# A two-layer mixer step: both key heads' values in column halves, three searches moved between stages

### What is the reference?

```python
def dsa_block(q, qi, w, qpos, k_all, v_all, ki_all, topk):
    sc = jnp.einsum('bthd,bsd->bths', qi.astype(f32), ki_all.astype(f32))
    sc = jnp.einsum('bths,bth->bts', jax.nn.relu(sc), w.astype(f32))
    sc = jnp.where(admissible[None], sc, -jnp.inf)
    vals, idx = lax.top_k(sc, topk)
    ...
    logits = jnp.einsum('bthgd,btshd->bthgs', qg, kg).astype(f32) * (HEAD_DIM ** -0.5)
    logits = jnp.where(valid[:, :, None, None, :], logits, -jnp.inf)
    p = jax.nn.softmax(logits, axis=-1).astype(vg.dtype)
    o = jnp.einsum('bthgs,btshd->bthgd', p, vg)

def mixer_layer(...):
    proj = jnp.einsum('btd,dn->btn', rms_norm(x, norm_g), w_in)
    ya = sparse_attention(...) * jax.nn.silu(ag)
    s_hgrn_new, ob = chunked_scan(gla_chunk, ...)
    s_ret_new, oc = chunked_scan(ret_chunk, ...)
    ...
    out = x + jnp.einsum('btm,md->btd', jnp.concatenate([ya, yb, yc], -1), w_out)
```

### What does the change do?

One values matmul of 65 columns (64 values and a column of constants that gave the sum of the probabilities) over 512 probabilities becomes, for both key heads together, four matmuls of 64 columns over 256 probabilities: those of key head 0 write partitions 0 to 63 of the bank, those of key head 1 partitions 64 to 127. The sums of probabilities are now added up over the key blocks in `psum`, one key head on DVE and the other on POOL, and brought to queries by eight matmuls of one column. The steps alternate between the key heads. The searches of blocks 2, 5 and 7 of both layers run inside the recurrent half, spread over blocks 3 and later: scores on PE in banks that are free between uses, counts on ACT in fixed places of a block, halvings on POOL, the mask stored in DRAM and loaded by the attention half. The weights of layer 1 are split in single pieces, four per block. The rotary table is loaded and scaled block by block. The loops of the recurrent half are unrolled; `yt`, `xr` and `oT` have one buffer instead of two, `pt` four instead of three; order, wishes and costs of `plan()` have new values.

```diff
+FINDS = (((2, 3), (5, 7), (7, 12)), ((2, 3), (5, 7), (7, 12)))
+FIND_SLOTS = ("early", "turned", "turned", "parts", "gates", "gates", "square", "input", "input", "keys")
+ORDER_0 = [2, 1, 5, 0, 6, 7, 10, 12, 16, 11, 15, 14, 13, 3, 9, 8, 4]
+ORDER_1 = [2, 1, 5, 0, 6, 7, 10, 12, 16, 11, 15, 14, 13, 3, 9, 8, 4]
-    BLOCKS = [1, 2, 0, 4, 6, 7, 8, 10, 9, 12, 11, 14, 15, 13, NB, 3, 5]
...
+                def score(t, *hs):
+                    k, i = scored(t)
+                    wd = find_tiles(k)[i][1]
+                    for h in hs:
...
+                        if h in (3, 4, 6, 7):
+                            pe.wait_ge(find_sem["added"], tile_no(k, i, {3: 0, 4: 1, 6: 2, 7: 4}[h]))
+                        mm(bank[:, 0:wd], q, find_keys[:, 0, 0:wd], start=True, stop=False)
+                        mm(bank[:, 0:wd], q, find_keys[:, 1, 0:wd], start=False, stop=True).then_inc(find_sem["scored"], 1)
...
+                def count(t, slot):
+                    for k, i in counts(t, slot):
+                        if i:
+                            act.wait_ge(find_sem["halved"], NIT * k + i)
...
+                        A(find_signs[:, 0:W], find_sc[:, 0:W], ACT.Sign, scale=-1.0, bias=find_value("mid"),
+                          accum_out=find_value("cnta")).then_inc(find_sem["counted"], 1)
...
-                if NB > 2:
+                if NB > 2 and not finds:
                     with pe.Fori(1, NB - 1, 2) as t:
...
+                for t in range(1 if finds else NB - 1, NB):
+                    block_of(t, P, t % 2)
...
-            rope = sb("rope", [P, NBLK, HD])
+            rope = sb("rope", [P, 2, HD])
...
             def steps(j):
-                return [(k0, kw, kv) for kv in range(2) for k0, kw in key_blocks(keys_of(j)[1])]
+                return [(k0, kw, kv) for k0, kw in key_blocks(keys_of(j)[1]) for kv in range(2)]
...
-                    mm(PV[0:HD + 1, 0:4 * T], va[c][0:kw, k0 // P, kv, :], pt[0:kw, (n - 1) % 3, 0:4 * T],
-                       start=(k0 == 0), stop=(k0 + kw == keys_of(j)[1])).then_inc(s["pv_ok"], 1)
+                    half = min(4 * T, 256)
+                    for n0 in range(0, 4 * T, half):
+                        for kv in range(2):
+                            last = mm(PV[kv * HD:(kv + 1) * HD, n0:n0 + half], va[c][0:kw, k0 // P, kv, :],
+                                      probabilities(j, 2 * r + kv)[:, n0:n0 + half], start=(r == 0 and n0 == 0),
+                                      stop=(k0 + kw == keys_of(j)[1] and n0 + half == 4 * T))
+                    last.then_inc(s["pv_ok"], 1)
+
+                def sums(j, _):
...
+                    for h in range(8):
+                        last = mm(out[0:T, h:h + 1], psum[:, j % 2, h // GRP, (h % GRP) * T:(h % GRP + 1) * T], sum_scale[:],
+                                  start=True, stop=True)
...
+                def add_odd(j, r):
...
+                    G.tensor_tensor(total, total, p, ALU.add).then_inc(s["add_ok1"], 1)
...
+                def add_even(j, r):
...
+                    V.tensor_tensor(total, total, p, ALU.add).then_inc(s["add_ok0"], 1)
```

More of the change, by code:

```diff
@@ L104, in rows_in @@
         return xs[l, r0:r0 + T, :] if l else xin[r0:r0 + T, :]
-    BLOCKS = [1, 2, 0, 4, 6, 7, 8, 10, 9, 12, 11, 14, 15, 13, NB, 3, 5]
-    FIRST_SEARCHED = [b for b in BLOCKS if (b == NB and PAST + TS > K_S) or (b < NB and (b + 1) * P > K_P)][:2]
+    BLOCKS = [[min(b, NB) for b in order] for order in (ORDER_0, ORDER_1)]
+    FOUND = [[s for s, _ in finds] for finds in FINDS]
+    FIRST_SEARCHED = [[b for b in BLOCKS[l] if b not in FOUND[l] and ((b == NB and PAST + TS > K_S) or (b < NB and (b + 1) * P > K_P))][0]
+                      for l in range(DEPTH)]
     KEY_PARTS = ((0, 512), (512, SEQ))
@@ new lines, in find_tiles @@
+            def find_tiles(k):
+                W = (finds[k][0] + 1) * P
+                return [(c, min(512, W - c)) for c in range(0, W, 512)]
+            scored_in, counted_in, masked_in, tiles_before = {}, {}, {}, [0]
+            for k, (found, first) in enumerate(finds):
+                for i in range(len(find_tiles(k))):
+                    scored_in[first + i] = (k, i)
+                tiles_before.append(tiles_before[-1] + len(find_tiles(k)))
+                b, at = first + len(find_tiles(k)) - 1, FIND_SLOTS.index("square")
+                for i in range(NIT):
+                    counted_in.setdefault((b, FIND_SLOTS[at]), []).append((k, i))
+                    b, at = (b, at + 1) if at + 1 < len(FIND_SLOTS) else (b + 1, 0)
+                masked_in[b + 1 if at else b] = k
@@ new lines, in scored, with counts, tile_no, find_value @@
+            def scored(t):
+                return scored_in.get(t) if isinstance(t, int) else None
+            def counts(t, slot):
+                return counted_in.get((t, slot), []) if isinstance(t, int) else []
+            def tile_no(k, i, h):
+                return 8 * (tiles_before[k] + i) + h + 1
+            def find_value(n):
+                at = {"rng": 0, "mid": 1, "cnta": 2, "dlt": 3, "lo": 4, "hi": 5, "chi": 6, "need": 7}[n]
+                return find_small[:, 58 + at:59 + at]
@@ L507, in project @@
                             last = mm(out, hTl[:, par, c, 0:T], weights(g, c, wh), start=False, stop=(c == DC - 1))
+                        score(t, *SCORED_AFTER.get((n, c), ()))
                     if g == 0:
@@ L517, in block_of @@
                     project(t, T, par, "bqf")
+                    score(t, 1)
                     if not isinstance(t, int) or t > 0:
@@ L616, in split_weights, with next_high @@
                         A(weights(g, c, wh), stage(i), ACT.Copy, scale=ng[:, c:c + 1]).then_inc(w_hi_ok, 1)
[L618 to L625, removed]
+                def next_high(t, v):
+                    act.wait_ge(next_in, 64 * t - 48 + 16 * v)
+                    if v or t > 1:
+                        act.wait_ge(next_st, 128 * t - 128 + 32 * v)
+                    c, src, hi, _ = next_chunk(t, v)
+                    A(hi, src, ACT.Copy, scale=ng_next[:, c:c + 1]).then_inc(next_hi, 1)
                 def x_squares(t):
@@ L746, in _ @@
                         block_of(t + 1, P, 0)
-                block_of(NB - 1, P, 1)
+                for t in range(1 if finds else NB - 1, NB):
+                    block_of(t, P, t % 2)
                 block_of(NB, TS, 0)
@@ L792, in _ @@
                     pool.sem_clear(used)
+                scale_rope(0)
                 block_of(0, P)
-                if NB > 1:
+                if NB > 1 and not finds:
                     with pool.Fori(1, NB) as t:
                         block_of(t, P)
+                for t in range(1 if finds else NB, NB):
+                    block_of(t, P)
                 block_of(NB, TS)
+                if finds:
+                    pool.wait_ge(find_sem["stored"], 16 * len(finds))
+                for used in find_sem.values():
+                    pool.sem_clear(used)
             @block.vector
@@ L1175, in n_main, with n_pairs, probabilities @@
                 return len(steps(j))
+            def n_pairs(j):
+                return len(key_blocks(keys_of(j)[1]))
+            later_pairs = [(j, r) for j in range(NBLK) for r in range(1, n_pairs(j))]
+            later_of = {pair: q for q, pair in enumerate(later_pairs)}
+            def probabilities(j, i):
+                kw, kv, T = steps(j)[i][1], steps(j)[i][2], queries(j)
+                if i < 2:
+                    return psum[0:kw, j % 2, kv, 0:4 * T]
+                return pt[0:kw, 2 * (later_of[j, i // 2] % 2) + kv, 0:4 * T]
             items = [("w", n, h) for n in range(DC) for h in range(D // PIECE)]
@@ L1289, in plan @@
-                        main.append((j, i))
-                    for kv in range(2):
-                        job("ACT", "out_copy", j, kv, 3.33 * T + 60, j + 0.5 * (kv + 1), ("values", j, (kv + 1) * n // 2 - 1),
-                            *([("out_turn", j - 1, kv)] if j else []))
-                        job("PE", "out_turn", j, kv, 450, j - 0.236 + 0.08 * kv, ("out_copy", j, kv),
-                            *([("normalise", j, 0)] if kv else [("residual", j - 1, 1)] if j else []))
-                        job("DVE", "normalise", j, kv, 620 + 560 * kv, j + 1.08 + 0.08 * kv, ("out_turn", j, kv), ("load_y", j, 0))
+                        r = i // 2
@@ new lines, in plan @@
+                        if r == 0:
+                            free = [("sums", j - 2, 0)] if j >= 2 else []
+                        else:
+                            q = later_of[j, r]
+                            free = [("values",) + later_pairs[q - 2], (f"add{kv}",) + later_pairs[q - 2]] if q >= 2 else []
+                        job("ACT", "exp", j, i, 3.33 * T + 60, wish + 1e-5, ("logits", j, i), *free)
+                        main.append((j, i))
+                        if r:
```

(39 more changed lines are left out.)

490 lines of the change are left out of this document (347 added, 143 removed).

### Where does the old version spend its time?

How to read it: one execution, slowest core, us unless ns; L and a number is a source line. 1 busy time by engine, 2 the same in 40 slices (tenths; PEclk the granted TensorE clock), 3 DMA queues, 4 the chain that set the end, 5 groups by cost and what they waited for, 6 DMA issues and landing times. The chain is left out here.

```text
span 3764.6 us, 56941 instructions
## 1 busy us (share of the span) xinstructions
PE 3496.1 (93%) x17512; PEld 1667.6 (44%) x17620; DVE 2624.7 (70%) x6163; ACT 2299.6 (61%) x4386; POOL 976.8 (26%) x1742
## 2 busy tenths in 40 slices
PE   5999999997799999999989999999968999989998
PEld 2555555553233333333445555555523333333344
DVE  7777777776777787766346766666667877868562
ACT  6343433344889999987323333333367999998962
POOL 0001111113754443334001100000146544433330
PEclk8999999998799999999999999999978999999999
DMA  5322222225211110000141111111143111000101
GB/s 198 89 84 84 78 80 82 73 62 142 87 59 41 33 34 28 27 20 28 68 190 32 36 39 37 40 38 40 47 129 95 44 37 36 31 25 25 34 19 37
DMA packets 174156, 226.62 MB, mean 60 GB/s; under 512 B 77542, under 2 KB 114150, under 8 KB 172139
## 3 DMA queue, kind: packets, MB, share of 16 engines
q1 hardware_dynamic: 171882, 220.01, 19.1%
q0 software_dynamic: 1408, 3.96, 0.3%
q10 hardware_dynamic: 640, 0.13, 0.0%
HBM read 146.63 MB, written 77.39 MB: 60 GB/s over the span
## 5 line engine op out<-in xcount | busy, mean ns | idle before, releaser
L504 PE MATMUL PJ<-arena,hTh 128*128 128x512 f16 (+2 forms) x2176 | 809.5, 372 | 17.0 <-DVE arena L1039 17.0
L505 PE MATMUL PJ<-arena,hTh 128*128 128x512 f16 (+2 forms) x2176 | 808.6, 372 | 0.0
L1648 ACT ACTIVATE arena<-arena 128x384 bf16<-128x384 f32 (+9 forms) x480 | 659.0, 1377 | 89.2 <-POOL arena L1708 78.1
L507 PE MATMUL PJ<-arena,hTl 128*128 128x512 f16 (+3 forms) x1904 | 703.0, 369 | 0.0
L1554 PE MATMUL PV<-pt,arena 128*65 128x512 f32 x1088 | 562.3, 603 | 47.8 <-ACT pt L1628 27.3
L1705 POOL TENSOR_SCALAR arena<-arena 128x1 f32<-128x1 f32 (+1 forms) x720 | 290.7, 404 | 939.4 <-ACT arena L1648 936.5
L1628 ACT ACTIVATE pt<-LG 128x512 f32<-128x512 f32 (+1 forms) x612 | 347.1, 589 | 137.3 <-PE LG L1539 93.7
L1708 POOL TENSOR_SCALAR arena<-arena 128x1 f32<-128x1 f32 (+1 forms) x720 | 397.5, 552 | 75.6
L1619 ACT ACTIVATE arena<-AX 128x512 f32<-128x512 f32 (+5 forms) x688 | 346.3, 588 | 46.7 <-PE AX L1510 38.4
L1648 ACT ACTIVATE arena<-sc,arena 128x896 bf16<-128x896 f32 (+4 forms) x240 | 331.5, 1381 | 40.8 <-POOL arena L1708 38.7
L1801 DVE SCALAR_TENSOR_TENSOR arena<-arena 128x512 f32<-128x512 f32 (+5 forms) x406 | 266.5, 693 | 80.4 <-ACT arena L1619 72.6
(11 more groups left out here) (279 smaller groups left out, 6067.7 us busy)
## 6 DMA issues: line engine op xcount, KB each, us to landing
yt<-y_d SPq DMA_DIRECT2D x32, 512.0 KB, 3.6
out<-xr SPq DMA_DIRECT2D x32, 512.0 KB, 2.6
w_stage<-in SPq DMA_DIRECT2D x28, 512.0 KB, 4.1
w_d<-w_stage SPq DMA_DIRECT2D x56, 256.0 KB, 2.3
arena<-w_d SPq DMA_DIRECT2D x14, 1024.0 KB, 11.2
arena<-in SPq DMA_DIRECT2D x36, 256.0 KB, 5.6
x<-in SPq DMA_DIRECT2D x16, 512.0 KB, 4.5
y_d<-ga SPq DMA_DIRECT2D x32, 256.0 KB, 2.0
```

Source lines behind the costliest of these rows:

```text
L504: mm(out, hTh[:, par, c, 0:T], weights(g, c, wh), start=(c == 0), stop=False)
L505: mm(out, hTh[:, par, c, 0:T], weights(g, c, wl), start=False, stop=False)
L507: last = mm(out, hTl[:, par, c, 0:T], weights(g, c, wh), start=False, stop=(c == DC - 1))
L1648: A(signs[p][0:T, 0:W], sc[u % 3][0:T, 0:W], ACT.Sign, scale=-1.0, bias=small[u % 3]["mid"][0:T, :], accum_out=small[u % 3]["cnta"][0:T, : ...
```

### What were the times without the change?

| | before |
|---|---|
| device time, median of 3 runs | 3764.61 us (3764.02 to 3766.56) |
| span of the profiled execution | 3764.6 us |
| PE busy | 3496.1 us (93%) |
| DVE busy | 2624.7 us (70%) |
| ACT busy | 2299.6 us (61%) |
| POOL busy | 976.8 us (26%) |
| DMA | 226.62 MB, mean 60 GB/s |

### What happened to the run time?

The edit saved 0.74% of the run time.

The changed kernel takes 3736.42 us (median of 4 runs, 3735.29 to 3741.68); the kernel before, on the same chip, 3765.59 us (4 runs, 3764.02 to 3767.38). The ratio is 0.9926, with a 95% interval of 0.9912 to 0.9940: faster by 29 us, where 120 were forecast.

The account below looks back on a forecast made before the run. The prediction took PE and ACT together to bound the middle of attention, and PE the recurrent half. 3764.6 - 2 x 85 (attention) + 2 x 25 (recurrent) gave about 3645 us, range 3555 to 3745 us.

Parts of the forecast that it names:

- neither then passes PE: Attention half: DVE and POOL get 136 additions each per layer (0.7 and 1.2 us), DVE regains 45 us; both stay below PE.
- The column halves overlap, at about 0.95 us per pair of steps instead of 1.7: Values steps in attention, on PE: 272 full steps per layer go from 234 us to about 130.
- The new sums: Sums of probabilities in attention, on PE: they cost perhaps 30 us a layer.
- About 90 us less PE per layer net, so that three engines end near 720 to 760 us of work: Attention half: cheaper values steps and 15 us of departing index scores, less new sums; work spans about 970 us.
- ScalarE loses about 95 us per layer, by counts, relus and output copies: Attention half, ACT: 72 departing counts give about 70 us per layer, relus and output copies some 25 us.
- The start of the attention half gets shorter: Start of attention, PE busy only 66 of 100 us: beginning with a mask-ready block should shorten it; no separate size.
- 85 us credited per attention half: Attention half of each layer: 85 us less time, credited because three engines end near 720 to 760 us of work.
- 25 us charged per recurrent half: Recurrent half, per layer: 15 us of scores add fully, PE waits for relu and addition, unrolled loops give a little back.
- The rival, the halves one after the other at 3785 us: Values step: PE keeps 1.7 us per pair, gains sums and recurrent stalls; near 3785 us; slower by over 0.2%: chance 0.11.

### Why the forecast had the direction right and the size wrong

**Main cause: the additions that form the sums of probabilities, 136 per layer on VectorE and 136 on GpSimd, take back 93.5 us.** With both cut to one column, and nothing else changed but the reciprocal behind them, the changed kernel takes 3642.9 us instead of 3736.4; with GpSimd's alone cut, 3665.8. The forecast was 3645, and the kernel before took 3765.6.

The step that failed is "neither then passes PE": the additions were estimated at 0.7 us on VectorE and 1.2 us on GpSimd, compared with PE's total, and left off the path. By totals it came true, and still the additions cost 93.5 us. Two things are wrong with it.

- The durations are those of one engine alone. In the attention half of layer 0 a VectorE addition of 128x512 took 0.71 us on average where no GpSimd addition overlapped it and 1.13 us where one did, and GpSimd's took 1.41 instead of 1.2. The holding up reached work that the change doesn't touch: an accumulation of index scores over 128x512 on VectorE averaged 778 ns before, 874 ns after, and 782 ns with GpSimd's additions cut. In the same half the same 1584 VectorE instructions took 785 us with GpSimd's additions and 735 without; before the change, with searches of three more blocks and no additions, VectorE had 701. GpSimd pays too: with VectorE's additions cut as well, its unchanged instructions went from 422 to 380 us, and of its small instructions of the bisection 63 of 576 lasted over 1 us after the change, 40 with both additions cut. The Trainium skill, in "SBUF — State Buffer", section "Who interferes with whom", states that a VectorE instruction with two inputs in SBUF contends with a GpSimd instruction that reads SBUF, and that the order of issue decides which of them blocks; this case's trace agrees, with 1.60 us instead of 0.69 for an addition that began 0.22 us into a GpSimd addition.
- An engine doesn't have to pass PE to cost time. The work of attention goes round PE, ScalarE, VectorE and GpSimd in chains (scores to accumulation, count to halving to count, probabilities to values), and after the change PE is busy 855, VectorE 785 and ScalarE 748 of the 988 us of attention in layer 0. Doubling the values matmuls added 117 us of PE per layer by their starts (95 us by its busy time, at a higher granted clock, 0.94 instead of 0.92) and about 60 us of time; cutting additions that no total showed as a limit gave 47 us per layer.

The other steps:

- *The column halves overlap, at about 0.95 us per pair of steps instead of 1.7*: right. A pair takes 1.02 us, which saves 92 us of PE per layer rather than 104 (an estimate from 136 pairs at 1.7 and 1.02 us). The Trainium skill, in "TensorEngine Tiling (Array Packing)", section "Key Properties", states that different tiles can execute matmuls in parallel; the trace agrees, with records that start 0.007 us apart and 1.02 us for a pair. The new sums have 34 us per layer in the record, where 30 were estimated.
- *About 90 us less PE per layer net, so that three engines end near 720 to 760 us of work*: too good. In the attention half of layer 0 PE fell by 53 us, from 909 to 855, at a granted clock of 0.92 instead of 0.94; VectorE ended at 785 and ScalarE at 748. PE's place near 760 doesn't follow from the forecast's own terms either: 909 less 90 is 819.
- *ScalarE loses about 95 us per layer, by counts, relus and output copies*: its busy time in the attention half of layer 0 fell by 81, from 829 to 748 us. The counts gave the 70 us that were forecast for them.
- *The start of the attention half gets shorter*: in the first 100 us of it PE was busy 57 before and 69 after.
- *85 us credited per attention half*: 37 and 39 measured; 85 and 94 with both additions cut. So the credit was right in size for a change without the cost of the additions, and this is partly luck: it was judged from totals that came out otherwise, not added up along a chain. It also hangs on the moved searches: with them back in the attention half it lost 103 and 106 us, and ended 66 and 68 us above before in spite of the cheaper values step (76 and 70 with before's order and wishes, though neither plan was made for that combination). The whole time was 159.9 us above that of the changed kernel, so beside the additions, and with this order and these wishes, the move nets 80 us per layer. The forecast had named the score matmuls and counts that leave and 45 us of searching on VectorE, and not that the searches' accumulations and halvings, which run on VectorE and GpSimd, are among what the additions collide with.
- *25 us charged per recurrent half*: 28 and 24 measured. The size was right, the place not. PE was to wait for the relu and the addition between score matmuls; instead the trace shows no wait of PE for these, the other scored blocks took 2.4 to 5 us longer, and 11 of the 24 to 28 us fell on one block, where PE waited 4.93 us for a load of what had been stored one block earlier and then ran at a granted clock of 0.50 for some 5 us.
- *The rival, the halves one after the other at 3785 us*: it did not happen, as a pair took 1.02 us and not 1.7. How 3785 us comes about the forecast doesn't add up.

What stays open: how the 71 us of GpSimd's additions split between VectorE being held up (51 us of its busy time in the attention half of layer 0) and GpSimd itself being taken when a halving is due; and what the halves alone are worth, with neither additions nor moved searches, which was not run. That ScalarE's exponentials wait for GpSimd to free their buffers is not seen: of ScalarE's 57 us of idle time before those that write these buffers in the attention half of layer 0, 0.7 us is put down to the addition on GpSimd, and with GpSimd's additions cut 53 us remain.

### What carries over to other kernels?

Price work that goes to VectorE and GpSimd together by what it does to the instructions already there: look up which of them read two inputs from SBUF, and expect both engines to grow by more than the new rows. Before a relief of the busiest engine is credited in full, set what the change adds to the second and third engine beside their free time in that stage; here three engines were level in the middle of the stage after it (263, 262 and 265 of 300 us), and each microsecond of the first was worth 0.5 to 0.6 of one. To price such an addition, cut it to one column and keep its waits: a single run then says what the work costs, what it does to its neighbours included.

### What did the runs show of the hardware?

- Four f32 matmuls of 256 columns on the two column halves take 1.02 us; issuing the halves of the array in turn (1.017 us), or both column ranges of one half first (1.023 us), made next to no difference to that.
- An operation of one column on GpSimd can last as long as what VectorE does beside it: 4.53 us beside the end of an addition and a scan of 4.15 us, where the mean of its group in that half is 0.52 us. The kernel before, without additions, has the same: 4.17 us beside a scan of 4.16 us. The profile's spans on GpSimd are rough.
- A stall of 4.93 us on PE was followed by some 5 us at a granted clock of 0.50, the level of 1.2 GHz. Matmuls of 512 columns started 0.43 us apart there instead of 0.215, so of the 4.8 us that PE was busy half was lost: the stall's price was about 7 us (4.93 + 2.4, an estimate) and not 5.
